# A two-layer streaming encoder on eight cores: the second layer's input norm moves into the first layer's tail, and the attention's exp and mask become one instruction each

## The chip, the cores and the metric

The kernel runs on all 8 cores of one Trainium2 chip, the same program on each. Core c takes prompt stream c mod 4; cores 0 to 3 take the first half of its 4096 rows and cores 4 to 7 the second half, and each core also takes one of 8 sample streams. No core talks to another. The metric is the device time of the slowest core. Engine names: PE is TensorE, DVE is VectorE, ACT is ScalarE, POOL is GpSimd, SP is SyncE, which here only issues DMAs. Each engine works through its own queue in order.

## The reference, cut to what matters

Layer A is a gated recurrent block, layer B is sliding-window attention with learned sinks. Cut to the formulas:

```python
def a_layer(x, ...):
    u = rms_norm(x, norm_g) @ w_in
    xb, gate = u[..., :D_RNN], u[..., D_RNN:]
    xc, conv_new = causal_conv(xb, conv_hist, conv_w, conv_b)     # width 4
    h, h_last = rglru(xc, h0, wa, ba, wx, bx, lam)                # h[t] = a[t] h[t-1] + b[t]
    return x + (h * jax.nn.silu(gate)) @ w_out, conv_new, h_last
def shared_kv(x, kv_norm, w_kv, k_norm):
    u = rms_norm(x, kv_norm) @ w_kv                               # k (normalized) and v, 2 heads of 64
def b_layer(x, ...):                                              # 16 query heads of 64
    q, gate = split(rms_norm(x, norm_g) @ w_in); q = rms_norm(q, q_norm) / 8
    s = q k^T - slope * dist                                      # own chunk and two chunks before
    p = exp(s - m) / (sum(exp(s - m)) + exp(sink - m))
    return x + ((p v) * jax.nn.silu(gate)) @ w_out
```

The model width is 1024. Both norms that read layer A's output (kv_norm and layer B's norm) share one normalization; their gains are folded into the weights.

## The kernel before, in words

Work goes by tiles of 128 rows. A core first runs 15 prefix tiles through a light phase A, which only carries the recurrent state (on cores 0 to 3 on zeros); then come 17 main tiles (the first is a halo tile that only needs K and V), and last a sample tile of 16 rows. `phaseA` is layer A on one tile, `phaseB` is K, V and layer B on one tile.

Phase A: load X, normalize it (`rms_to_T`: square with a sum on ACT, a power on POOL, a scaling on DVE, eight transposes on PE into PT0, a copy back on ACT), 64 matmuls with WinA into PA, copy them to XB, 64 more into PB for the gate (tanh on ACT, then the product SG on DVE), the convolution as 32 DVE steps of 128x128 (8 TENSOR_SCALAR, then 24 SCALAR_TENSOR_TENSOR), two gate products (WGA into PA, WGX into PB) with 16 tanh of 128x128, exp, exp and square root on ACT, a multiply on POOL, 8 scans on DVE that carry the state through HC, the product HG, 16 matmuls with WoutA into PA, and the residual add X1 = X + PA on DVE. X has one buffer, so the next tile's load waits for that add.

Phase B: normalize X1 (the same `rms_to_T`, with tiles SMB, BB_[0] and BB_[1]), 8 matmuls with Wkv into PD, the K chain on DVE (copy, square, sum, a power on POOL, KOUT, KD), two transposes of KD, then 64 matmuls with WinB into PC for the queries, their norm (square, PE sums into PD, Ln and Exp on ACT, product QN on DVE), 16 matmuls of 512 columns with WinB into PC for the gate (tanh, product SGB), then four attention steps. A step is, for each of two blocks (keys of the tile before, keys of this tile): 4 score matmuls into one bank of PC, exp of 128x512 on ACT into PeT, multiplication with a mask table (EA or EB) on POOL into PTt; then 8 matmuls with VA into PD and four DVE instructions (SMO, reciprocal, two products). After the four steps: 8 transposes, a copy OGT, 16 matmuls with WoutB into PC, the add X1 + PC, and the store of y.

What sets the order: both phases are Python generators that emit instructions and stop at each `yield`. `run_streams` puts phase B of tile i and phase A of tile i+1 side by side and always advances the one whose last emitted step has the earlier estimated end (`_est`, from simple costs by engine and size); the engines' queues hold the instructions in the order of emission. Phase B is listed first, so it is emitted first at the start of a pair. The helper `op` adds semaphore waits from the buffers that are read and written; an instruction that waits holds up all behind it on its engine. DMAs of both phases go through SP's queue, in order of emission. All instructions stand on the helper's line L64 in the profile, so groups go by tile names. The calls that use it are `run_streams` at the end of `build` and this loop:

```python
    for i in range(len(tiles)):
        gens = [phaseB(tiles[i])]
        if i + 1 < len(tiles):
            gens.append(phaseA(tiles[i + 1]))
        run_streams(gens)
```

Of the kernel before, what the change touches and what calls it, by code (L numbers as in the profile page):

```python
# [6 lines left out]
F32 = mybir.dt.float32  # L7
# [5 lines left out]
D = 1024  # L13
# [175 lines left out]
def build(seq=SEQ):  # L189
# [50 lines left out]
    IDF, bIDF = sb("IDF", [128, 128], F32)  # L240
    IDB, bIDB = sb("IDB", [128, 128], BF16)
    BON, bBON = sb("BON", [128, 128], BF16)
    EA, bEA = sb("EA", [128, N_HEADS, 128], BF16)
    EB, bEB = sb("EB", [128, N_HEADS, 128], BF16)
    PVT, bPVT = sb("PVT", [128, 120], F32)
    C8, bC8 = sb("C8", [128, NCH], F32)
    CH, bCH = sb("CH", [128, NCH], F32)
# [98 lines left out]
    op("act", [bSINKE, bMNEG], [bSINKE],  # L346
       lambda e: e.activation(SINKE[:, :], SINKE[:, :], AF.Exp, bias=MNEG[:, 0:1]))

    for (E_, bE_, dcol, mcol, Tt) in ((EA, bEA, 0, 256, T[3]), (EB, bEB, 128, 384, T[4])):
        for h0 in range(0, N_HEADS, 8):  # L350
            for h in range(h0, h0 + 8):
                slope = float(2.0 ** (-8.0 * (h + 1) / N_HEADS))
                op("act", [T[2][1]], [Tt[1]],
                   lambda e, h=h, h0=h0, slope=slope, Tt=Tt, dcol=dcol: e.activation(
                       v3(Tt[0])[:, h - h0, :], T[2][0][:, dcol:dcol + 128], AF.Exp, scale=-slope))
            op("dve", [T[2][1], Tt[1]], [bE_],
               lambda e, E_=E_, h0=h0, Tt=Tt, mcol=mcol: e.tensor_tensor(
                   E_[:, h0:h0 + 8, :], v3(Tt[0]),
                   T[2][0][:, mcol:mcol + 128].unsqueeze(1).to_broadcast([128, 8, 128]), ALU.mult))
# [63 lines left out]
    def rms_to_T(Xsrc, bXsrc, SM_, bSM, XNb, XTb):  # L423
        XN, bXN = XNb
        XT_, bXT = XTb
        op("act", [bXsrc], [bXN, bSM],
           lambda e: e.activation(XN[:, :], Xsrc[:, :], AF.Square, accum_out=SM_[:, 0:1]))
        op("dve", [bSM], [bSM],
           lambda e: e.tensor_scalar(SM_[:, 1:2], SM_[:, 0:1], 1.0 / D, EPS, ALU.mult, ALU.add))
        op("pool", [bSM, bCONSTS], [bSM],  # L430
           lambda e: e.tensor_tensor(SM_[:, 2:3], SM_[:, 1:2], CONSTS[:, 1:2], ALU.pow))
        op("dve", [bXsrc, bSM], [bXN],
           lambda e: e.tensor_scalar(XN[:, :], Xsrc[:, :], SM_[:, 2:3], None, ALU.mult))
        yield
# [30 lines left out]
    def phaseA(tp):  # L465
# [155 lines left out]
            yield  # L621
        op("dve", [bXt, bP0], [bX1c], lambda e: e.tensor_tensor(X1c[:, :], Xt[:, :], P0[:, :], ALU.add))
        yield

    def phaseB(tp):
        nv = tp["nv"]
# [1 line left out]
        K2t, bK2l, VAt, bVAl = tp["K2"], tp["bK2"], tp["VA"], tp["bVA"]  # L628
        cur, prev, kmcol = tp["cur"], tp["prev"], tp["kmcol"]
        so = tp["state_out"]  # L630
        yield from rms_to_T(X1c, bX1c, SMB, bSMB, BB_[0], BB_[1])
        X1T3 = v3(BB_[1][0])
        bX1T = BB_[1][1]
        yield
        for kc in range(NCH):
            op("pe", [bX1T, bWkv], [bPD],
               lambda e, kc=kc: e.matmul(PD[:, 0:256], X1T3[:, kc, :], Wkv[:, kc, :], start=(kc == 0), stop=(kc == NCH - 1)),
# [70 lines left out]
        for step in range(4):  # L708
            kvh, hf = step // 2, step % 2
            PeT, bPe = TB[2 + step % 2]  # L710
            PTt, bPTt = BB_[4 + step % 2]
            SMO_, bSMO = SMO[step % 2]
            blocks = ((prev, 0, bPC0, EA), (cur, 1, bPC1, EB))
            for (slot, bank, bBank, E_) in blocks:
                for j in range(4):
                    hh = kvh * 8 + hf * 4 + j
                    oc, par = hh // 2, hh % 2
                    op("pe", [bK2l[slot], bQN], [bBank],
                       lambda e, slot=slot, bank=bank, j=j, oc=oc, par=par, kvh=kvh: e.matmul(
                           PC[:, bank * 512 + j * 128:bank * 512 + (j + 1) * 128], K2t[:, slot, kvh, par, :],  # L720
                           QN3[:, oc, :], start=True, stop=True),
                       inc=(j == 3))
                op("act", [bBank, bMNEG], [bPe],
                   lambda e, bank=bank, PeT=PeT: e.activation(PeT[:, bank * 512:(bank + 1) * 512],
                                                              PC[:, bank * 512:(bank + 1) * 512], AF.Exp, bias=MNEG[:, 0:1]))
                h0 = kvh * 8 + hf * 4
                op("pool", [bPe, bEA, bEB], [bPTt],
                   lambda e, bank=bank, PeT=PeT, PTt=PTt, E_=E_, h0=h0: e.tensor_tensor(
                       PTt[:, bank * 512:(bank + 1) * 512].rearrange("p (j q) -> p j q", j=4),
                       PeT[:, bank * 512:(bank + 1) * 512].rearrange("p (j q) -> p j q", j=4),  # L730
                       E_[:, h0:h0 + 4, :], ALU.mult))
                yield
            for j in range(4):
                op("pe", [bPTt, bVAl[prev]], [bPD],
                   lambda e, j=j, PTt=PTt, kvh=kvh: e.matmul(PD[:, j * 65:(j + 1) * 65], PTt[:, j * 128:(j + 1) * 128],
                                                             VAt[:, prev, kvh, :], start=True, stop=False), inc=False)
                op("pe", [bPTt, bVAl[cur]], [bPD],
                   lambda e, j=j, PTt=PTt, kvh=kvh: e.matmul(PD[:, j * 65:(j + 1) * 65], PTt[:, 512 + j * 128:512 + (j + 1) * 128],
                                                             VAt[:, cur, kvh, :], start=False, stop=True), inc=(j == 3))
            yield  # L740
            O3 = PD[:, 0:260].rearrange("p (j e) -> p j e", e=65)
            h0 = kvh * 8 + hf * 4
            op("dve", [bPD, bSINKE], [bSMO],
               lambda e, O3=O3, SMO_=SMO_, h0=h0: e.tensor_tensor(
                   SMO_[:, 0:4].unsqueeze(2), O3[:, :, 64:65], SINKE[:, h0:h0 + 4].unsqueeze(2), ALU.add))
# [51 lines left out]
    def sample_hist(XBt, bXB):
# [158 lines left out]
```

How the kernel before makes its waits and increments, by code:

```python
    def _waits(self, e, reads, writes):  # L100
        need = {}
        deps = []
        for b in reads:
            if b.w is not None:
                deps.append(b.w)
        for b in writes:
            if b.w is not None:
                deps.append(b.w)
            deps.extend(b.r.values())
        for key, sem, val in deps:
            if key == ("e", "pe") and e == "pe":
                continue
            if key not in need or need[key][1] < val:
                need[key] = (sem, val)
        for key, (sem, val) in need.items():
            if self.waited[e].get(key, -1) >= val:
                continue
            self.eng[e].wait_ge(sem, val)
            self.waited[e][key] = val
# [41 lines left out]
    def dma(self, q, out, in_, reads, writes, **kw):  # L161
        fin = self._est(q, reads, writes, 2500.0)
        self._waits(q, reads, writes)
        slot = self.dcnt[q] % self.NSLOT
        use = self.dcnt[q] // self.NSLOT
        key = ("d", q, slot)
        sem = self.dsem[q][slot]
        if use > 0 and self.waited[q].get(key, -1) < 16 * use:
            self.eng[q].wait_ge(sem, 16 * use)
            self.waited[q][key] = 16 * use
        self.eng[q].dma_start(out=out, in_=in_, **kw).then_inc(sem, 16)
        self.ninst += 1
        self.dcnt[q] += 1
        tok = (key, sem, 16 * (use + 1))
        self.tfin[(tok[0], tok[2])] = fin
        self._record(tok, reads, writes)
```

## Time and profile before

| | |
|---|---|
| median of 3 runs | 2255.09 us (2254.01 to 2256.16) |
| the profiled execution's own time | 2255.48 us |
| its span, slowest core (core 1) | 2254.1 us |
| spans of the 8 cores | 2238.1 to 2254.1 us |
| busy on that core: PE, DVE, ACT, POOL | 880.7, 1014.0, 810.0, 246.1 us |
| mean granted TensorE clock on that core | 0.661 |

The span is the time from the first to the last instruction on the core; the run's time is 1.4 us longer. The busy shares are averages over the whole span. A pair of phases (phase B of a tile beside phase A of the next) shows as one period of the timeline; the residual add X<-X,PA marks its end. In timeline rows a bracket says how long the engine sat idle before the row and what released it.

### The profile page before, as it was taken

The numbers are of one execution on the slowest core, as the hardware profiler recorded it, in microseconds if no ns is written. First come the engines' busy times: TensorE is split into PE (matmuls) and PEld (weight loads), VectorE is DVE, ScalarE is ACT, GpSimd is POOL, SyncE is SP. The second block draws the span as 40 slices with busy tenths as digits, with TensorE's granted clock in tenths as the row PEclk, the third lists the DMA queues.
The fourth block names the chain that finished last, engine by engine and source line by source line (L and its number), as shares of the span: only waits on it lengthen the run. The fifth ranks groups of instructions, "written<-read, shape, count | busy, mean of one in ns | idle before, by whom it ended". The sixth has DMA issues, their size and how long they took to land.

```text
span 2254.1 us, 24788 instructions; the slowest of 8 cores (2238.1 to 2254.1 us)
## 1 busy us (share of the span) xinstructions
PE 880.7 (39%) x8089; PEld 652.6 (29%) x8089; DVE 1014.0 (45%) x2206; ACT 810.0 (36%) x1293; POOL 246.1 (11%) x226
## 2 busy tenths in 40 slices
PE   0111123223222254463453453554554554543534
PEld 0101123223222232342332332332332432432422
DVE  2254455655643334434445435435435435435341
ACT  2123444455432323424424433333333333334232
POOL 0000000000000002102112112112112112112021
PEclk9955556566556576665776676676676776765766
DMA  3433310000000000000000000000000000000100
GB/s 86 114 105 110 121 57 19 19 10 19 10 1 0 10 10 19 1 19 19 1 19 19 1 19 19 1 19 9 11 19 0 20 19 1 20 20 1 14 10 2
DMA packets 28215, 56.16 MB, mean 25 GB/s; under 512 B 11231, under 2 KB 15735, under 8 KB 28087
## 3 DMA queue, kind: packets, MB, share of 16 engines
q1 hardware_dynamic: 28087, 54.57, 8.1%
q8 instruction: 65, 1.06, 0.2%
q14 instruction: 63, 0.52, 0.1%
HBM read 45.93 MB, written 8.75 MB: 24 GB/s over the span
## 4 chain that ended last, share of the span: by engine, by line
PE 27%; DVE 26%; ACT 20%; issue 11%; DMA 10%; POOL 4%; DVEq 1%; ACTq 0%; SPq 0%; another core or an unknown queue 0%; POOLq 0%
DVE TA L64 16%; PE PA L64 12%; PE PC L64 10%; ACT TA L64 8%; ACT TB L64 4%; DVE TB L64 3%; ACT L64 3%; ACT BA L64 3%; DMA X<-xp 3%; PE PB L64 2%; DMA TA<-w_in_b 2%; PE PT L64 2%; POOL TA L64 2%; POOL BB L64 2%; DVE BA L64 2%
## 5 line engine op out<-in xcount | busy, mean ns | idle before, releaser
L64 DVE SCALAR_TENSOR_TENSOR TA<-XB,PVT,TA 128x128 f32<-128x128 f32 x600 | 237.1, 395 | 60.3 <-DVE TA L64 1.4
L64 POOL TENSOR_TENSOR BB<-TB,EA 128x512 bf16<-128x512 f32 x68 | 87.9, 1293 | 695.3 <-ACT TB L64 695.3
L64 PE MATMUL PD<-VA,BB 128*128 128x65 bf16 x512 | 35.2, 229 | 311.3 <-POOL BB L64 311.3
L64 PE MATMUL PA<-BA,WinA 128*128 128x128 bf16 x1600 | 141.2, 262 | 28.7 <-ACT BA L64 28.7
L64 DVE SCALAR_TENSOR_TENSOR TA<-TA,PB 128x1024 f32<-128x1024 f32 x18 | 22.0, 1221 | 288.4 <-ACT TA L64 288.4
L64 ACT ACTIVATE BB<-PT 128x1024 bf16<-128x1024 bf16 x43 | 44.1, 1025 | 273.4 <-PE PT L64 273.4
L64 PE MATMUL PA<-WoutA,BA 128*128 128x512 bf16 x288 | 101.0, 514 | 96.7 <-DVE SMO L64 59.2
L64 PEld LDWEIGHTS PA<-BA,WinA 128*128 128x128 bf16 x1600 | 128.3, 121 | 34.4 <-issue 34.4
L64 PE MATMUL PC<-WinB,BB 128*128 128x512 bf16 x272 | 101.7, 555 | 86.2 <-DVE BB L64 86.2
L64 PE MATMUL PA<-BA,WGA 128*128 128x128 bf16 x400 | 46.6, 308 | 222.4 <-ACT BA L64 222.4
L64 DVE TENSOR_TENSOR_SCAN TA<-TA,HC 128x128 f32<-128x128 f32 x192 | 120.1, 625 | 22.5 <-POOL TA L64 5.8
L64 ACT ACTIVATE TB<-PC,MNEG 128x512 f32<-128x512 f32 x136 | 93.0, 683 | 102.2 <-POOL BB L64 56.2
L64 ACT ACT_TABLE_LOAD x84 | 107.8, 1283 | 46.1 <-PE PA L64 14.6
L64 PEld LDWEIGHTS PD<-VA,BB 128*128 128x128 bf16 x512 | 27.3, 118 | 324.5 <-issue 324.5
L64 PEld LDWEIGHTS PA<-BA,WGA 128*128 128x128 bf16 x400 | 40.7, 142 | 227.9 <-issue 227.9
L64 POOL TENSOR_TENSOR SMB<-SMB,CONSTS 128x1 f32<-128x1 f32 x26 | 14.2, 545 | 772.3 <-DVE SMB L64 772.3
L64 DVE TENSOR_TENSOR SMO<-PD,SINKE 128x4 f32<-128x4 f32 x68 | 10.8, 159 | 189.0 <-PE PD L64 189.0
L64 DVE TENSOR_SCALAR TA<-XB,PVT 128x128 f32<-128x128 f32 x200 | 69.2, 346 | 57.5 <-ACT XB L64 38.2
L64 PE MATMUL PT<-IDB,BB 128*128 128x128 bf16 x344 | 37.3, 273 | 140.1 <-DVE BB L64 130.6
L64 ACT ACTIVATE TA<-PA,BAH 128x128 f32<-128x128 f32 x200 | 73.9, 369 | 43.9 <-PE PA L64 28.8
L64 POOL TENSOR_TENSOR BB<-TB,EB 128x512 bf16<-128x512 f32 x68 | 78.3, 1152 | 96.8 <-ACT TB L64 96.8
L64 PE MATMUL PC<-BB,K 128*128 128x128 bf16 x512 | 64.1, 291 | 42.9 <-DVE TB L64 42.9
(141 smaller groups left out, 2049.9 us busy)
## 6 DMA issues: line engine op xcount, KB each, us to landing
X<-xp SPq DMA_DIRECT2D x17, 512.0 KB, 4.0
TA<-w_in_b SPq DMA_DIRECT2D x16, 512.0 KB, 3.6
yp<-X SPq DMA_DIRECT2D x16, 512.0 KB, 2.9
X<-xpre SPq DMA_DIRECT2D x15, 512.0 KB, 3.3
TB<-w_in_a SPq DMA_DIRECT2D x8, 512.0 KB, 5.8
TA<-w_in_a SPq DMA_DIRECT2D x8, 512.0 KB, 3.7
TA<-w_out_a SPq DMA_DIRECT2D x8, 512.0 KB, 3.2
TA<-w_out_b SPq DMA_DIRECT2D x8, 512.0 KB, 3.4
```

The lines of the kernel that those rows point to most:

```text
L64: return f(*a, **kw)
```

## The change

Three edits. First, the normalization of X1 leaves the head of phase B and is emitted at the end of phase A, with a small tile of its own (SMX), phase A's XN as scratch, and a result tile that alternates between BB_[1] and a new X1T2; phase B reads that tile and later puts OGT into it. Second, in each attention step the two exps of 128x512 become one of 128x1024 that waits for both banks of PC, and the two mask multiplications become one of 128x1024. Third, for that the two mask tables EA and EB become one, EAB.

```diff
+        yield from rms_to_T(X1c, bX1c, SMX, bSMX, bs["XN"], tp["X1T"])
+        yield
 
     def phaseB(tp):
...
-        yield from rms_to_T(X1c, bX1c, SMB, bSMB, BB_[0], BB_[1])
-        X1T3 = v3(BB_[1][0])
-        bX1T = BB_[1][1]
-        yield
+        X1T3 = v3(tp["X1T"][0])
+        bX1T = tp["X1T"][1]
...
-            blocks = ((prev, 0, bPC0, EA), (cur, 1, bPC1, EB))
-            for (slot, bank, bBank, E_) in blocks:
+            blocks = ((prev, 0, bPC0), (cur, 1, bPC1))
+            for (slot, bank, bBank) in blocks:
...
-                op("act", [bBank, bMNEG], [bPe],
-                   lambda e, bank=bank, PeT=PeT: e.activation(PeT[:, bank * 512:(bank + 1) * 512],
-                                                              PC[:, bank * 512:(bank + 1) * 512], AF.Exp, bias=MNEG[:, 0:1]))
-                h0 = kvh * 8 + hf * 4
-                op("pool", [bPe, bEA, bEB], [bPTt],
...
-                yield
+            op("act", [bPC0, bPC1, bMNEG], [bPe],
+               lambda e, PeT=PeT: e.activation(PeT[:, :], PC[:, :], AF.Exp, bias=MNEG[:, 0:1]))
+            h0 = kvh * 8 + hf * 4
+            op("pool", [bPe, bEAB], [bPTt],
+               lambda e, PeT=PeT, PTt=PTt, h0=h0: e.tensor_tensor(
+                   PTt[:, :].rearrange("p (b j q) -> p b j q", b=2, j=4),
+                   PeT[:, :].rearrange("p (b j q) -> p b j q", b=2, j=4),
+                   EAB[:, :, h0:h0 + 4, :], ALU.mult))
+            yield
...
-        OGT, bOGT = BB_[1]
+        OGT, bOGT = tp["X1T"]
...
+            X1T=(BB_[1] if j % 2 == 0 else X1T2),
```

Since the emission order comes from estimated ends, the edits also reorder instructions that they do not touch. DVE at the start of a steady pair, before; SMB and BB are the norm of X1, SMA and BA that of X, COPY to KD is the K chain:

```order
L64 TENSOR_TENSOR X_1<-X_1,PC 128x1024
L64 TENSOR_SCALAR SMB<-SMB 128x1
L64 TENSOR_SCALAR BB<-X_0,SMB 128x1024
L64 TENSOR_SCALAR SMA<-SMA 128x1
L64 TENSOR_SCALAR BA<-X,SMA 128x1024
L64 COPY TB<-PD 128x256
L64 TENSOR_TENSOR TB<-TB 128x128
L64 TENSOR_REDUCE SMK<-TB 128x2
L64 TENSOR_SCALAR SMK<-SMK 128x2
L64 TENSOR_TENSOR TB<-TB,SMK 128x128
L64 TENSOR_TENSOR KOUT<-TB,GK 128x128
L64 TENSOR_TENSOR KD<-KOUT,GQ 128x256
```

The same place on DVE in the changed kernel:

```order
L64 TENSOR_TENSOR X_0<-X,PA 128x1024
L64 TENSOR_SCALAR SMX<-SMX 128x1
L64 TENSOR_SCALAR BA<-X_0,SMX 128x1024
L64 COPY TB<-PD 128x256
L64 TENSOR_TENSOR TB<-TB 128x128
L64 TENSOR_REDUCE SMK<-TB 128x2
L64 TENSOR_SCALAR SMK<-SMK 128x2
L64 TENSOR_TENSOR TB<-TB,SMK 128x128
L64 TENSOR_TENSOR KOUT<-TB,GK 128x128
L64 TENSOR_SCALAR SMA<-SMA 128x1
L64 TENSOR_SCALAR BA<-X,SMA 128x1024
L64 TENSOR_TENSOR KD<-KOUT,GQ 128x256
```

The norm of X1 stands first in both; the norm of X has gone from ahead of the K chain to near its end. On PE the transposes of KD, which stood behind the first 16 WinA matmuls, now stand ahead of X's transposes.

DVE in the middle of a pair, before; TA<-TA,PB is phase A's SG, BB<-PC,TB is QN, TB<-TB,PC is SGB, and the rows with XB are the convolution:

```order
L64 SCALAR_TENSOR_TENSOR TA<-TA,PB 128x1024
L64 TENSOR_TENSOR BB<-PC,TB 128x1024
L64 TENSOR_SCALAR TA<-XB,PVT 128x128 x8
L64 SCALAR_TENSOR_TENSOR TA<-XB,PVT,TA 128x128 x8
L64 SCALAR_TENSOR_TENSOR TB<-TB,PC 128x1024
L64 SCALAR_TENSOR_TENSOR TA<-XB,PVT,TA 128x128 x16
L64 TENSOR_TENSOR SMO<-PD,SINKE 128x4
```

And in the changed kernel:

```order
L64 TENSOR_TENSOR BB<-PC,TB 128x1024
L64 SCALAR_TENSOR_TENSOR TA<-TA,PB 128x1024
L64 SCALAR_TENSOR_TENSOR TB<-TB,PC 128x1024
L64 TENSOR_SCALAR TA<-XB,PVT 128x128 x8
L64 SCALAR_TENSOR_TENSOR TA<-XB,PVT,TA 128x128 x12
L64 TENSOR_TENSOR SMO<-PD,SINKE 128x4
L64 RECIPROCAL SMO<-SMO 128x4
```

SGB has moved ahead of the whole convolution, and the first step's four SMO instructions stand inside it. On PE the last 16 of PB's 64 matmuls now stand between the two halves of the 16 with 512 columns that SGB needs.

PE at the end of a pair, before; PT<-IDB,BB are the transposes of phase B's output in the third row and of X1 in the last:

```order
L64 MATMUL PD<-VA,BB 128x65 x8
L64 MATMUL PA<-WoutA,BA 128x512 x8
L64 MATMUL PT<-IDB,BB 128x128 x8
L64 MATMUL PA<-WoutA,BA 128x512 x8
L64 MATMUL PC<-WoutB,BB 128x512 x16
L64 MATMUL PT<-IDB,BB 128x128 x8
```

And in the changed kernel:

```order
L64 MATMUL PD<-VA,BB 128x65 x8
L64 MATMUL PT<-IDB,BB 128x128 x8
L64 MATMUL PC<-WoutB,X1T 128x512 x16
L64 MATMUL PA<-WoutA,BA 128x512 x16
L64 MATMUL PT<-IDB,BA 128x128 x8
L64 MATMUL PD<-Wkv,BB 128x256 x8
```

WoutB has moved ahead of WoutA. On DVE phase B's add, X1 + PC, now stands after four of the eight scans instead of after phase A's residual add, and on SP the store of y, which waits for it, is still ahead of the load of the next X.

## Rows read from the trace of the kernel before

**Rows 1.** The page, busy time of each engine (share of the span, instructions).

```profile
PE 880.7 (39%) x8089; PEld 652.6 (29%) x8089; DVE 1014.0 (45%) x2206; ACT 810.0 (36%) x1293; POOL 246.1 (11%) x226
```

**Rows 2.** Timeline of DVE, residual adds: start, duration, instruction, count, idle before.

```profile
799.67 1.22 DVE L64 TENSOR_TENSOR X<-X,PA 128x1024 f32<-128x1024 f32 x1 [5.62 <-PE PA L64]
...
1144.62 1.22 DVE L64 TENSOR_TENSOR X<-X,PA 128x1024 f32<-128x1024 f32 x1 [4.89 <-PE PA L64]
...
1229.68 1.22 DVE L64 TENSOR_TENSOR X<-X,PA 128x1024 f32<-128x1024 f32 x1 [5.15 <-PE PA L64]
...
2184.42 1.22 DVE L64 TENSOR_TENSOR X<-X,PA 128x1024 f32<-128x1024 f32 x1 [7.60 <-PE PA L64]
```

**Rows 3.** Timeline of PE, one pair: Wkv, X's transposes, WinA, PB, WGA.

```profile
1152.91 1.87 PE L64 MATMUL PD<-Wkv,BB 128*128 128x256 bf16 x8 [1.32 <-ACT BB L64]
1157.73 1.01 PE L64 MATMUL PT<-IDB,BA 128*128 128x128 bf16 x8 [2.95 <-DVE BA L64]
1160.00 1.86 PE L64 MATMUL PA<-BA,WinA 128*128 128x128 bf16 x16 [1.27 <-ACT BA L64]
...
1168.62 1.95 PE L64 MATMUL PB<-BA,WinA 128*128 128x128 bf16 x32
...
1197.37 1.86 PE L64 MATMUL PA<-BA,WGA 128*128 128x128 bf16 x16 [3.90 <-ACT BA L64]
```

**Rows 4.** Timeline of DVE, convolution, a step's last small instruction, scans.

```profile
1178.91 3.52 DVE L64 TENSOR_SCALAR TA<-XB,PVT 128x128 f32<-128x128 f32 x8
...
1187.27 8.69 DVE L64 SCALAR_TENSOR_TENSOR TA<-XB,PVT,TA 128x128 f32<-128x128 f32 x16
...
1196.95 0.43 DVE L64 SCALAR_TENSOR_TENSOR BB<-TB 128x256 bf16<-128x256 f32 x1
...
1215.27 6.45 DVE L64 TENSOR_TENSOR_SCAN TA<-TA,HC 128x128 f32<-128x128 f32 x8
```

**Rows 5.** Timeline of ACT, X's square and the two copies of K.

```profile
1154.62 1.06 ACT L64 ACTIVATE BA<-X 128x1024 bf16<-128x1024 f32 x1 [1.85 <-DMA X<-xp]
...
1162.18 0.85 ACT L64 ACTIVATE K<-PT 64x256 bf16<-64x256 bf16 x2 [2.32 <-PE PT L64]
```

**Rows 6.** Chain of waits, phase B's add and X's load: start, us, what.

```profile
1148.00 1.23 DVE X L64
1150.12 4.42 DMA X<-xp
```

**Rows 7.** Timeline of DVE, the scaling of X and the K chain's ends.

```profile
1156.83 0.75 DVE L64 TENSOR_SCALAR BA<-X,SMA 128x1024 bf16<-128x1024 f32 x1 [0.80 <-POOL SMA L64]
1157.50 0.42 DVE L64 COPY TB<-PD 128x256 f32<-128x256 f32 x1
...
1161.07 0.43 DVE L64 TENSOR_TENSOR KD<-KOUT,GQ 128x256 bf16<-128x256 f32 x1 [0.46 <-DVE KOUT L64]
```

**Rows 8.** Timeline of ACT, table loads, first Ln, gate tanh; first row a prefix tile.

```profile
682.90 1.28 ACT L64 ACT_TABLE_LOAD   x1 [2.53 <-PE PB L64]
...
1170.93 0.69 ACT L64 ACTIVATE TB<-PD,EPS_T 128x512 f32<-128x512 f32 x1 [0.98 <-PE PD L64]
...
1174.15 1.28 ACT L64 ACT_TABLE_LOAD   x1
1175.45 1.02 ACT L64 ACTIVATE TA<-PB 128x1024 f32<-128x1024 f32 x1
```

**Rows 9.** Timeline of PE, 16 matmuls of 512 columns after a pause and without.

```profile
1179.15 5.68 PE L64 MATMUL PC<-WinB,BB 128*128 128x512 bf16 x16 [5.21 <-DVE BB L64]
...
1229.34 3.62 PE L64 MATMUL PC<-WoutB,BB 128*128 128x512 bf16 x16
```

**Rows 10.** Timeline of all engines, a DVE product beside a POOL multiply.

```profile
1212.72 2.34 POOL L64 TENSOR_TENSOR TA<-TA 128x1024 f32<-128x1024 f32 x1 [1.31 <-DVE SMO L64]
...
1213.44 1.90 DVE L64 SCALAR_TENSOR_TENSOR BB<-TB 128x256 bf16<-128x256 f32 x1
```

**Rows 11.** Timeline of ACT, the second half's exp of the first attention step.

```profile
1190.11 0.69 ACT L64 ACTIVATE TB<-PC,MNEG 128x512 f32<-128x512 f32 x1 [1.45 <-POOL BB L64]
```

More of the change, by code:

```diff
@@ L242, in build @@
     BON, bBON = sb("BON", [128, 128], BF16)
-    EA, bEA = sb("EA", [128, N_HEADS, 128], BF16)
-    EB, bEB = sb("EB", [128, N_HEADS, 128], BF16)
+    EAB, bEAB = sb("EAB", [128, 2, N_HEADS, 128], BF16)
+    bEA = bEB = bEAB
     PVT, bPVT = sb("PVT", [128, 120], F32)
@@ L260, in build @@
     KM, bKM = sb("KM", [128, 3], F32)
+    SMX, bSMX = sb("SMX", [128, 8], F32)
+    X1T2 = sb("X1T2", [128, D], BF16)
     EPS_T, bEPS = sb("EPS_T", [128, 1], F32)
@@ L347, in build @@
        lambda e: e.activation(SINKE[:, :], SINKE[:, :], AF.Exp, bias=MNEG[:, 0:1]))
-    for (E_, bE_, dcol, mcol, Tt) in ((EA, bEA, 0, 256, T[3]), (EB, bEB, 128, 384, T[4])):
+    for (E_, bE_, dcol, mcol, Tt) in ((EAB[:, 0], bEA, 0, 256, T[3]), (EAB[:, 1], bEB, 128, 384, T[4])):
         for h0 in range(0, N_HEADS, 8):
@@ L722, in phaseB @@
                        inc=(j == 3))
-                op("act", [bBank, bMNEG], [bPe],
-                   lambda e, bank=bank, PeT=PeT: e.activation(PeT[:, bank * 512:(bank + 1) * 512],
-                                                              PC[:, bank * 512:(bank + 1) * 512], AF.Exp, bias=MNEG[:, 0:1]))
-                h0 = kvh * 8 + hf * 4
-                op("pool", [bPe, bEA, bEB], [bPTt],
[L728 to L731, printed above, removed]
-                yield
+            op("act", [bPC0, bPC1, bMNEG], [bPe],
[7 more added lines that the diff above has]
+            yield
             for j in range(4):
@@ L802, in build @@
         Hprev=((lambda c: PVT[:, 88 + c:89 + c]), bPVT), X1=X1[sc], carry=False, bs=BS0, XBn=XBS[0], idx=-1, dep=None,
+        X1T=(BB_[1] if sc == 0 else X1T2),
         K2=K2S, bK2=bK2Ss, VA=VAS, bVA=bVASs, cur=1, prev=0, kmcol=1, hist_init=sample_hist,
```

## The prediction

> **What bounds the kernel now.** I read the page first: on the slowest core no engine is busy more than 45% of the span [rows 1], so the time is a chain of waits, not an engine's work. Then I read VectorE's timeline for one instruction that comes once per tile, the residual add that ends phase A (X<-X,PA). It stands 17 times from tile 1 to the sample tile; first and last are 1384.75 us apart, so 16 pairs "phase B of tile i beside phase A of tile i+1" take 86.5 us each, and a steady one takes 1229.68 - 1144.62 = 85.06 us [rows 2]. The rest of the span, about 870 us, is setup and the prefix tiles, which the change leaves alone.
>
> Within a pair the chain of waits runs through phase A: the state carried from tile to tile is in it, and there is one X buffer. Its load goes out only after the add. Phase B fills gaps; it costs time where its instructions stand ahead of phase A's in an engine's queue. So the question is how the new emission order lays the two phases in the queues. I count from the start of the residual add (t = 0 at 1144.62) in four legs: to the convolution's first instruction (34.29 us, at 1178.91); from there to the first gate product (18.46, at 1197.37); to the first scan (17.90, at 1215.27); to the next add (14.41) [rows 2, 3, 4].
>
> **The change part by part.**
>
> **Leg 1, add to convolution.** The norm of X1 stood at the head of phase B, which is emitted first, so on VectorE it was already ahead of the norm of the next X. Moving it into phase A's tail changes nothing by itself. What changes is what follows it: VectorE now has the whole K chain (copy to KOUT) ahead of the scaling of X, and TensorE has the K transposes ahead of X's. Step by step:
> - The add is 1.2 us; a norm from its square to the first product that reads it takes 1160.00 - 1154.62 = 5.4 [rows 3, 5]. So Wkv starts at 6.7, takes 1.9 [rows 3], and the copy from PD starts at 8.7. The load of X takes 4.4 us once its queue is free [rows 6]; it and X's square are hidden behind this.
> - From the copy to the end of KD took 1157.50 to 1161.50, 4.0 us, 0.46 of it idle before KD [rows 7]. The scaling of X now lies between KOUT and KD; from the end of X's square (1155.68) to the end of its scaling (1157.58) took 1.9 [rows 5, 7]. Its square is long done, so 4.0 - 0.5 + 1.9 = 5.4: KD ends at 14.1.
> - From KD's end to the end of the two K copies took 1.5 [rows 5, 7]; then 0.15 to TensorE and 1.0 for X's transposes [rows 3]: TensorE starts on the WinA and WinB products at 16.8. Before it was 15.4.
> - Those products took 1160.00 to 1168.62, 8.6 us [rows 3]: done at 25.4, in either mixture.
> - ScalarE's copy of XB (1.0), then Ln. The last table before was Sqrt's, and the exponentials of phase B that used to come between no longer do, so a table load stands in front of Ln: 1.28. In the trace a load waits with the instruction it serves (2.53 us idle for PB, then the load) [rows 8]. The two Ln and Exp took 1170.93 to 1174.15, 3.2 us [rows 8]; the query scaling, of the add's shape, takes 1.2 as it does: queries ready at 32.3.
> - Now VectorE has the query scaling, then the A gate product, then the B gate product, and only then the convolution. Before, the B gate product stood after 16 of the convolution's 32 steps, so the 16 products of the B gate ran under the convolution. Those 16 took 5.7 us after a pause, and WoutB's 16 of the same shape 3.6 without one [rows 9]. Eight of them now precede the last 16 PB products (0.9): PB is done at 35.1, the tanh table (1.28) and tanh (1.0) end at 37.5, the A gate product (1.2 again) at 38.7, the B gate tanh at 38.6, its product at 39.9 [rows 8]. The convolution starts at 40.0.
>
> That is 5.7 later. Bounds: 4.2 where both table loads run ahead of their waits; 7.8 where the 16 products take the 5.7.
>
> **The skill on table loads.** Here the load from 1174.15 takes 1.28 us and the tanh behind it starts at 1175.45, 0.02 after its end [rows 8]. The Trainium skill (ScalarE: Activation LUTs, What ACT_TABLE_LOAD costs) adds a drain of about 1380 ns to each switch. No such gap shows in these rows; by that rule two loads on this path would make 1.4 us more each, an estimate of some 45 us over 16 pairs.
>
> **Leg 2, convolution.** Of the 18.46, the B gate product (1.2) leaves. Four small instructions of attention step 0 come in, after 20 of 32 steps: they took 1195.96 to 1197.38, 1.4 us [rows 4]. GpSimd's masks fall into this leg, as before, but as two of 1024 columns where there were two of 512. While GpSimd runs, a VectorE instruction with two inputs waits for its end: one of 256 columns took 1.90 instead of 0.43 beside a 2.34 us GpSimd multiply [rows 4, 10]. Before, the last 16 steps took 8.69 where the first 8 took 3.52, so 7.0 without masks and some 1.5 for them [rows 4]. A mask of 1024 columns is as wide as that multiply, so now the second costs 1.9, and the first between 0 (it may lie beside the eight one-input steps) and 1.9; I take 0.9. 18.46 - 1.2 + 1.4 - 1.5 + 2.8 = 20.0: 1.5 later (0.6 to 2.5).
>
> **The batched exp and mask themselves.** The two halves did not overlap before: the second exp waited 1.45 us for the first half's mask, because both write one buffer [rows 11]. One exp of 1024 (1.0, as a tanh) for two of 0.69 saves 0.4 on ScalarE, while scores now wait for both banks; both are within 0.5 us a step and only the tail feels them. The Trainium skill speaks against the change here (Perfetto Trace Analysis, Optimizing Scalar/DVE Operations): where ScalarE and VectorE are not saturated, breaking instructions up may let work complete sooner. That would hold if the halves ran side by side; the wait in [rows 11] says they did not, so by the rule the loss would be some 1 us a step, by the row none.
>
> **Leg 3, gates to scan.** ScalarE does 16 tanh, two exp, a table load and Sqrt in a row; phase B puts two exps of 1.0 between, as it had three or four of 0.69. I take 0 (-0.6 to +0.8).
>
> **Leg 4, scan to add.** The scan loses the two masks that ran beside it (about -1.5) and WoutA the eight transposes between its halves (-1.0, as X's eight took [rows 3]). But phase B's final add (1.2) now stands after four of eight scans and waits for WoutB, ahead of WoutA on TensorE, 3.6 to 5.7 us long from about 1.5 us before the first scan: a wait of 0 to 1.7. The sum is -1.3 to +0.4; with TensorE idle ahead of WoutB the wait is likelier, and I take -0.1.
>
> **Sum.** 5.7 + 1.5 + 0 - 0.1 = 7.1 us a pair, 16 pairs: 114. The first pair has only K and V in phase B and pays the 1.4 of the K chain; the last tile alone gains and loses under 2. The profiled execution took 2255.48 us (span 2254.1), 0.4 above the median of the runs: 2255.1 + 115 = 2370 us, 5% slower.
>
> **The rivals.**
> - **Faster.** Before, the load of X stood in SP's queue behind the store of y, which waited for WoutB and phase B's add: it started at 1150.12, 4.3 us after X's last reader ended at 1145.84 [rows 2, 6]. Behind that add itself (end 1149.22) it started 0.9 later. Now phase B's add is emitted earlier, and the load can start 0.9 after its last reader. With WoutA no longer split that is up to 3.4 + 1.0 = 4.4 us a pair, 70 in all: 2185. It decides only if X's arrival sets the first product, that is if the K chain runs fast enough to start products before 15.4; [rows 3, 5, 7] give 16.8. 6%.
> - **No change.** Phase B runs earlier now, so what leg 1 loses returns as shorter waits in legs 2 to 4: 2255. It would need 7 us back, and phase A's own instructions from the first convolution step on have few waits to give. 4%.
> - **A larger loss.** TensorE, idle more often, does the B gate and WoutB at its slow pace throughout (2.1 and 1 us), and the last phase B step ends after Sqrt, so TI waits (0.8): 11 us a pair, 2432. Sixteen products took 1.86 us after a pause where 32 took 1.95 without one [rows 3]. 15%.
> - A loss between 5 and 65 us, with the convolution starting near 37: 6%.
>
> **How the numbers follow.** The forecast has 69%. The legs' bounds would give 2.9 to 11.5 us a pair if all fell one way; I take 3.9 to 10 and so 2319 to 2418. Two runs of this kernel differ by 0.1% and I call 0.2% no change. Faster 6%, same 4%, slower 90%.
>
> **What would show it.** A pitch of about 92 us between residual adds; products 16.8 us after the add, behind the K transposes; a table load in front of Ln; the convolution 40 us after the add with VectorE idle before the B gate product; one convolution step of about 2.3 us per pair; phase B's add among the scans. I am wrong if the convolution starts by 35, or if the legs after it shrink by what the first one loses.

## The result, and the profile after

The changed kernel took 2362.9 us (median of 8 runs, 2359.5 to 2366.9) where the kernel before took 2255.2 (8 runs): a ratio of 1.0474, 95% interval 1.0457 to 1.0490. The forecast was 2370 us. The profiled execution took 2367.0 us, span 2365.7 on core 6, 111.6 more than the span before. Its page, the line that answers to [rows 1]:

```profile
PE 882.2 (37%) x8037; PEld 670.8 (28%) x8089; DVE 994.3 (42%) x2206; ACT 790.9 (33%) x1225; POOL 224.8 (10%) x158
```

DVE, ACT and POOL are each about 20 us less busy, and the kernel is slower: still a chain of waits. VectorE's timeline, the residual adds as in [rows 2] and, between two of them, what answers to [rows 4, 7]:

```profile
808.62 1.22 DVE L64 TENSOR_TENSOR X<-X,PA 128x1024 f32<-128x1024 f32 x1 [6.04 <-PE PA L64]
...
1177.85 1.22 DVE L64 TENSOR_TENSOR X<-X,PA 128x1024 f32<-128x1024 f32 x1 [5.49 <-PE PA L64]
...
1190.57 0.75 DVE L64 TENSOR_SCALAR BA<-X,SMA 128x1024 bf16<-128x1024 f32 x1 [0.80 <-POOL SMA L64]
1191.23 0.42 DVE L64 TENSOR_TENSOR KD<-KOUT,GQ 128x256 bf16<-128x256 f32 x1
...
1208.11 1.23 DVE L64 TENSOR_TENSOR BB<-PC,TB 128x1024 bf16<-128x1024 f32 x1 [15.98 <-ACT TB L64]
1215.52 1.22 DVE L64 SCALAR_TENSOR_TENSOR TA<-TA,PB 128x1024 f32<-128x1024 f32 x1 [6.18 <-ACT TA L64]
1216.66 1.21 DVE L64 SCALAR_TENSOR_TENSOR TB<-TB,PC 128x1024 f32<-128x1024 f32 x1
1217.79 5.48 DVE L64 TENSOR_SCALAR TA<-XB,PVT 128x128 f32<-128x128 f32 x8
1223.38 7.13 DVE L64 SCALAR_TENSOR_TENSOR TA<-XB,PVT,TA 128x128 f32<-128x128 f32 x12
...
1231.85 5.36 DVE L64 SCALAR_TENSOR_TENSOR TA<-XB,PVT,TA 128x128 f32<-128x128 f32 x12
...
1256.26 2.25 DVE L64 TENSOR_TENSOR_SCAN TA<-TA,HC 128x128 f32<-128x128 f32 x4 [2.85 <-POOL TA L64]
1259.83 1.22 DVE L64 TENSOR_TENSOR X<-X,PC 128x1024 f32<-128x1024 f32 x1 [1.32 <-PE PC L64]
1260.97 2.24 DVE L64 TENSOR_TENSOR_SCAN TA<-TA,HC 128x128 f32<-128x128 f32 x4
...
1270.05 1.22 DVE L64 TENSOR_TENSOR X<-X,PA 128x1024 f32<-128x1024 f32 x1 [5.44 <-PE PA L64]
...
2296.49 1.22 DVE L64 TENSOR_TENSOR X<-X,PA 128x1024 f32<-128x1024 f32 x1 [6.39 <-PE PA L64]
```

The 16 pairs take 2296.49 - 808.62 = 1487.87 us where they took 1384.75 [rows 2]: 103.1 of the 111.6, or 6.4 a pair. The pair shown takes 1270.05 - 1177.85 = 92.20 us, 7.1 more than the 85.06 of [rows 2]. Of the rest 6.3 lie in the first pair (808.62 - 733.05 = 75.57 from the halo tile's add to the next, 799.67 - 730.38 = 69.29 before), 2.2 in the prefix and the end. TensorE's timeline in the same pair, answering to [rows 3] (one of WoutB's 16 matmuls is missing from the trace):

```profile
1191.80 0.37 PE L64 MATMUL PT<-IDB,KD 128*128 128x128 bf16 x2 [5.58 <-DVE KD L64]
1193.26 1.01 PE L64 MATMUL PT<-IDB,BA 128*128 128x128 bf16 x8 [1.09 <-ACT K L64]
1194.07 2.95 PE L64 MATMUL PC<-X1T,WinB 128*128 128x128 bf16 x32
...
1205.65 0.38 PE L64 MATMUL PD<-BB,BON 128*128 128x512 bf16 x1 [3.27 <-ACT TB L64]
1205.86 4.46 PE L64 MATMUL PB<-BA,WinA 128*128 128x128 bf16 x48
1210.38 1.67 PE L64 MATMUL PC<-WinB,X1T 128*128 128x512 bf16 x7
1211.89 1.06 PE L64 MATMUL PB<-BA,WinA 128*128 128x128 bf16 x16
...
1238.62 1.87 PE L64 MATMUL PA<-BA,WGA 128*128 128x128 bf16 x16 [5.62 <-ACT BA L64]
...
1255.07 4.65 PE L64 MATMUL PC<-WoutB,X1T 128*128 128x512 bf16 x15 [1.64 <-ACT X1T L64]
```

And ScalarE's, answering to [rows 8]:

```profile
1203.52 1.28 ACT L64 ACT_TABLE_LOAD   x1
1204.82 0.69 ACT L64 ACTIVATE TB<-PD,EPS_T 128x512 f32<-128x512 f32 x1
...
1213.03 1.28 ACT L64 ACT_TABLE_LOAD   x1 [5.02 <-PE PB L64]
1214.32 1.02 ACT L64 ACTIVATE TA<-PB 128x1024 f32<-128x1024 f32 x1
```

The legs of all kernels, read in the same way: medians over the 16 pairs on the slowest core of each profiled run, products and convolution counted from the residual add, us. A median passes over irregular pairs, the mean pair has them in; the most irregular is the last, which stands beside the sample tile (94.8 us before, 102.2 changed, 92.0 in run 4).

| kernel | products | convolution (leg 1) | leg 2 | leg 3 | leg 4 | mean pair | time |
|---|---|---|---|---|---|---|---|
| before | 14.8 | 34.1 | 18.9 | 17.9 | 14.4 | 86.5 | 2255 |
| changed | 16.0 | 39.8 | 20.8 | 17.6 | 14.0 | 93.0 | 2363 |
| 1 norm alone | 16.1 | 39.9 | 20.3 | 17.9 | 11.2 | 90.6 | 2329 |
| 2 batching alone | 11.9 | 31.4 | 19.2 | 22.2 | 12.5 | 86.4 | 2255 |
| 3 X first | 11.8 | 31.4 | 19.2 | 22.2 | 12.5 | 86.5 | 2257 |
| 4 both tables ahead | 16.0 | 37.2 | 20.8 | 17.5 | 15.7 | 90.9 | 2330 |
| 5 gate held | 16.1 | 36.9 | 18.8 | 22.3 | 11.3 | 90.0 | 2316 |
| 6 add held | 16.1 | 40.4 | 20.8 | 17.5 | 9.9 | 89.6 | 2312 |
| 7 reordered | 11.8 | 31.4 | 19.3 | 19.2 | 11.7 | 82.1 | 2184 |
| 8 Ln ahead | 16.1 | 38.4 | 20.8 | 17.5 | 15.6 | 92.6 | 2358 |
| 9 reordered, tanh | 11.8 | 31.4 | 19.2 | 19.0 | 11.1 | 82.1 | 2182 |
| 10 reordered, halves | 11.8 | 32.1 | 19.4 | 23.9 | 9.9 | 86.2 | 2249 |
| 11 tables and add | 16.0 | 37.2 | 20.8 | 17.5 | 9.9 | 86.0 | 2260 |

### The profile page after: what moved, and what is told of

It is laid out like the page before. It is cut to its first block, busy times and chain, and to the rows that moved or that the text cites. A ratio compares the mean times of both kernels' runs of the same rounds, so it can differ in the third digit from the quotient of the medians.

```text
span 2365.7 us, 24419 instructions; the slowest of 8 cores (2349.9 to 2365.7 us)
## 1 busy us (share of the span) xinstructions
PE 882.2 (37%) x8037; PEld 670.8 (28%) x8089; DVE 994.3 (42%) x2206; ACT 790.9 (33%) x1225; POOL 224.8 (10%) x158
## 4 chain that ended last, share of the span: by engine, by line
DVE 28%; PE 27%; ACT 19%; issue 13%; DMA 7%; POOL 4%; DVEq 1%; ACTq 0%; SPq 0%; POOLq 0%; another core or an unknown queue 0%
DVE TA L64 17%; PE PC L64 9%; PE PA L64 9%; ACT TA L64 7%; DVE TB L64 5%; PE PB L64 5%; ACT L64 4%; DMA TA<-w_in_b 3%; ACT TB L64 3%; PE PD L64 2%; PE PT L64 2%; POOL BB L64 2%; ACT BA L64 2%; DVE BA L64 2%; DVEq L118 1%
## 5 line engine op out<-in xcount | busy, mean ns | idle before, releaser
L64 POOL TENSOR_TENSOR BB<-TB,EAB 128x1024 bf16<-128x1024 f32 x68 | 144.3, 2123 | 847.3 <-ACT TB L64 747.5
L64 ACT ACTIVATE BA<-X 128x1024 bf16<-128x1024 f32 x43 | 45.3, 1053 | 351.8 <-DVE X L64 307.6
L64 DVE TENSOR_TENSOR BB<-PC,TB 128x1024 bf16<-128x1024 f32 x17 | 20.8, 1225 | 262.9 <-ACT TB L64 262.9
L64 DVE TENSOR_SCALAR TA<-XB,PVT 128x128 f32<-128x128 f32 x200 | 99.7, 499 | 55.8 <-ACT XB L64 36.8
L64 ACT ACTIVATE TB<-PC,MNEG 128x1024 f32<-128x1024 f32 x68 | 75.3, 1108 | 134.5 <-PE PC L64 134.5
L64 DVE TENSOR_TENSOR_SCAN TA<-TA,HC 128x128 f32<-128x128 f32 x192 | 92.7, 483 | 63.5 <-POOL TA L64 48.4
L64 PE MATMUL PT<-IDB,BA 128*128 128x128 bf16 x344 | 40.5, 290 | 183.8 <-DVE BA L64 165.1
L64 PE MATMUL PB<-BA,WinA 128*128 128x128 bf16 x1152 | 94.1, 258 | 0.0
L64 PEld LDWEIGHTS PB<-BA,WinA 128*128 128x128 bf16 x1152 | 91.2, 120 | 5.8
L64 PEld LDWEIGHTS PA<-WoutA,BA 128*128 128x128 bf16 x288 | 34.0, 123 | 186.4 <-issue 174.3
L64 PEld LDWEIGHTS PT<-IDB,BA 128*128 128x128 bf16 x344 | 30.7, 129 | 196.9 <-issue 196.9
L64 ACT ACTIVATE TA<-PA,BAH 128x128 f32<-128x128 f32 x200 | 73.5, 367 | 37.2 <-PE PA L64 20.9
```

Source lines behind the costliest of these rows:

```text
L64: return f(*a, **kw)
```

## The experiments

**1 and 2: each part alone.** In the first the changed kernel gets the two exps and masks back; the second is the kernel before with the batching alone.

```diff
-            op("act", [bPC0, bPC1, bMNEG], [bPe], ... PC[:, :], AF.Exp
+                op("act", [bBank, bMNEG], [bPe], ... PC[:, bank * 512:(bank + 1) * 512], AF.Exp
```

> The changed kernel with each attention step's exp and mask split in two again, so only the norm of X1 has moved. Its emission order in the first leg (add to convolution) is that of the changed kernel: X's norm behind the K chain, B gate product ahead of the convolution. Theory (the emission order costs the time, the instructions themselves do not): about as slow as the full change, 2355 us (2335 to 2375), convolution again some 40 us after the residual add. Rival (the wider exp and mask cost the time, by longer steps and longer holds of VectorE): near 2255 us, convolution at about 34 us.

> The kernel before with one exp and one mask of 1024 columns per step; the norm of X1 stays in phase B. Its first leg has the order of before. Theory (order): first leg no longer than before (34.3 us) and perhaps 3 us shorter, since phase B's add and store now come before phase A's add and no longer hold the load of X; three instead of two attention steps stand ahead of the scans (about 4 us more in the third leg), the last leg 2 to 3 us shorter: 2235 us (2210 to 2262). Rival (the wider exp and mask cost the time): 2330 us or more.

Norm alone: 2329.3 us, 1.0329 (1.0310 to 1.0349). Direction as the theory had it, but below its interval. Batching alone: 2255.2, 0.9984 (0.9969 to 0.9999), inside its interval, but without the 20 us that the theory hoped for: leg 1 is 2.7 us shorter and leg 4 1.9, leg 3 4.3 longer. So the moved norm makes the new leg 1 by itself, and the batching, worth nothing alone, costs 34 us on top of it, in leg 4.

**3: X first.** The whole change, with phase B's K chain held in the emission until phase A has emitted the norm of X. Held generators let the other go on:

```diff
+            elif r < 0.0:
+                times[j] = max(times) + 1.0
...
+        while tp["with"] is not None and not EVENTS.get(("xt", tp["with"])):
+            yield "blocked"
         Ksq, bKsq = TB[0]
```

> The changed kernel with all its edits; phase B is only held back, at emission, from its K chain until phase A has emitted the norm of its X. By the estimates that follow from it, the whole first leg then has the order of before (A gate product, query scaling, 16 convolution steps, B gate product, 16 steps). Theory (order): the loss is gone, first products 12 to 13 us after the residual add, convolution at 31 to 33 us, 2240 us (2215 to 2265). Rival (the moved norm and the wide instructions cost the time wherever they stand): 2340 to 2365 us.

2256.7 us, 0.9999 (0.9990 to 1.0009). All three edits are in it, and the loss is gone; leg 1 is even 2.7 us shorter than before and leg 4 1.9. Leg 3, 4.3 longer, gives that back. ScalarE's timeline in this kernel, and POOL's at the same place:

```profile
1473.09 1.28 ACT L64 ACT_TABLE_LOAD   x1
1474.39 1.15 ACT L64 ACTIVATE TA<-TA,CONSTS 128x1024 f32<-128x1024 f32 x1
1475.56 1.28 ACT L64 ACT_TABLE_LOAD   x1
1476.85 1.12 ACT L64 ACTIVATE TB<-PC,MNEG 128x1024 f32<-128x1024 f32 x1
```

```profile
1478.23 2.12 POOL L64 TENSOR_TENSOR BB<-TB,EAB 128x1024 bf16<-128x1024 f32 x1 [6.51 <-ACT TB L64]
1480.31 2.34 POOL L64 TENSOR_TENSOR TA<-TA 128x1024 f32<-128x1024 f32 x1
```

The square root ends at 1475.54; the multiply that needs it starts at 1480.31, since the last step's mask stands ahead of it and waits for a table load and an exp.

**4: both tables loaded ahead**, by a Ln of one column at the head of phase B and a tanh behind the Exp of the query norm.

```diff
+        op("act", [bCONSTS], [bPRE], lambda e: e.activation(PRE[:, 0:1], CONSTS[:, 0:1], AF.Ln))
...
+        op("act", [bCONSTS], [bPRE], lambda e: e.activation(PRE[:, 1:2], CONSTS[:, 0:1], AF.Tanh))
         QN, bQN = BB_[2]
```

> The changed kernel with two tiny activations added (128x1): an Ln at the start of phase B and a tanh right behind the Exp of the query norm, so that both table loads run while ScalarE is idle. Order otherwise the same. Theory: the Ln's load lies on the path with its full 1.28 us, the tanh's with about 0.75 (then the products of the B gate end last): 2.0 us a pair, 2330 us (2318 to 2345). Rival (the loads are hidden beside other waits): 2363 us.

2329.6 us, 1.0322 (1.0307 to 1.0338), as expected, but in part by luck. The convolution starts 2.6 us earlier; leg 4 grows by 1.7. The fifteen pairs ahead of the last gained 1.6 us each and not 2.0; 10.2 of the 33.9 us that the sixteen gained come from the last pair alone (102.2 to 92.0), and there the emission order changed too: VectorE has the A gate product ahead of the B gate product, where the changed kernel has it behind.

**5: the gate product held** until 16 convolution steps are emitted, the K chain left ahead.

```diff
+        while tp["with"] is not None and not EVENTS.get(("conv16", tp["with"])):
+            yield "blocked"
         SGB, bSGB = TB[1]
```

> The changed kernel, with phase B's gate tanh and gate product held in the emission until 16 of phase A's 32 convolution steps stand in VectorE's queue, as they stood before the change; the K chain keeps its new place. Nothing is left out. Main theory: the loss comes from the K chain and its transposes ahead of the norm of X (products 16.0 us after the add) and from what follows them (PB's last 16 matmuls behind the first 8 of phase B's gate, the table load in front of Ln); the gate product ahead of the convolution is only the last 1.2 us of it. So the convolution starts near 38.8 instead of 39.8, and the gate product returns inside the convolution: no gain, 2355 to 2385 us. Rival: the gate product ahead of the convolution is the main loss; with it held the convolution starts near 35 and the time falls to about 2290 us.

2316.1 us, 1.0275 (1.0258 to 1.0292): between the theories, and the first was wrong that nothing would be gained. Leg 1 is 2.9 shorter, not 1.0; leg 2 is 2.0 and leg 4 2.7 shorter, leg 3 4.7 longer. Besides the gate product's 1.2 the load in front of Ln is gone: the held steps end so late that an exp follows the square root and leaves a table with Ln loaded. ScalarE's timeline in this kernel, then TensorE's:

```profile
1326.41 1.28 ACT L64 ACT_TABLE_LOAD   x1
1327.71 1.11 ACT L64 ACTIVATE TB<-PC,MNEG 128x1024 f32<-128x1024 f32 x1
...
1370.45 0.68 ACT L64 ACTIVATE TB<-PD,EPS_T 128x512 f32<-128x512 f32 x1
```

```profile
1371.27 0.38 PE L64 MATMUL PD<-BB,BON 128*128 128x512 bf16 x1 [1.63 <-ACT TB L64]
1371.48 2.84 PE L64 MATMUL PB<-BA,WinA 128*128 128x128 bf16 x48
```

PB's 48 matmuls take 2.84 us behind a pause of 1.63, against 4.46 behind 3.27 above. The load in front of Ln holds TensorE too: the second sum into PD waits for the first Ln, and PB stands behind it.

**6: the add held** until phase A's HG is emitted, so that the scans stay together.

```diff
+        while b_held(tp, "hg"):
+            yield "blocked"
         op("dve", [bX1c, bPC], [bX1c, bPC0, bPC1],
```

> The changed kernel, with phase B's final add (X1 + PC) held in the emission until phase A's product HG stands in VectorE's queue; so the 8 scans are not split and the add doesn't wait for WoutB among them. Nothing is left out. Moving the norm alone took 11.2 us from scan to add where the changed kernel takes 14.0, and its scans were not split. Theory: the split scans are the whole of that difference, 2 to 2.5 us a pair come back, 2327 us (2315 to 2345). Rival: the difference comes from elsewhere (the last step's work ahead of the scans), and the time stays at 2363.

2312.1 us, 1.0257 (1.0242 to 1.0273): more gained than expected. Leg 4 falls by 4.0 us, more than the 2.7 by which it was longer than in run 1, where the eight scans run without a break; so scans split by an add that waits for WoutB account for what the batching cost on top of the norm.

**8 and 11: one table alone, and tables with the add held.** The edits are those above.

> The changed kernel, with one addition: a Ln of one column at the head of phase B, so that the Ln table is loaded there and not between the copy of XB and the first Ln; the load in front of the gate tanh stays. Nothing is left out. Theory: this load costs more than its 1.28 us, because the second of the two sums into PD waits for the first Ln, PB's last 48 products stand behind that sum, and TensorE, after the longer pause, does them at its slow pace (4.46 us instead of 2.84 in the run with the gate product held, where the load was gone): the gate tanh 2.1 us earlier, the convolution near 38.0 instead of 39.8, 1.8 us a pair, 2334 us (2322 to 2348). Rival: only the 1.28 us, 2342 us, with PB at its slow pace.

2358.0 us, 1.0463 (1.0433 to 1.0492): a miss. PB runs at 2.84 in most pairs, as the theory said; the convolution's 38.4 lies between its 38.0 and the 38.5 of the rival. But leg 4 took 1.6 back, as in run 4, and the 5 us that are left come from the last pair (95.9 for 102.2). A window of this kernel over WoutB (PEclk is the granted clock):

```profile
core 5: us, PE busy (x) PEld busy (x) DVE busy (x) ACT busy (x) POOL busy (x), PEclk, DMA share, GB/s
1434.00:1441.00 7.00, 6.21 (x16) 2.16 (x16) 1.93 (x4) 0.58 (x1) 2.21 (x1) 0.57 0.00 0
```

The granted clock is 0.57 while WoutB runs; in the changed kernel it was higher at this place (15 of the 16 matmuls are in the trace; all 16 took about 5.0):

```profile
core 6: us, PE busy (x) PEld busy (x) DVE busy (x) ACT busy (x) POOL busy (x), PEclk, DMA share, GB/s
1254.00:1260.00 6.00, 4.65 (x15) 1.83 (x16) 2.10 (x5) 0.55 (x1) 2.15 (x1) 0.70 0.00 0
```

That WoutB's pace is what lengthens leg 4 shows inside run 4, where it changes from pair to pair: behind 16 matmuls in 5.04 us, at a granted clock of 0.72, phase B's add waited 1.32 us, and behind 16 in 6.53, at 0.56, it waited 2.8; leg 4 is 13.6 to 14.0 us in the quick pairs and 15.7 to 16.3 in the slow ones.

> The changed kernel with both tables loaded ahead and with phase B's add held behind HG, the edits of two earlier runs together. Nothing is left out. In the runs that loaded a table ahead, leg 4 grew by 1.6 us (13.95 to 15.6) while the convolution came 1.4 to 2.6 us earlier; WoutB's 16 matmuls took 6.2 to 6.5 us there where the changed kernel needed about 5. Theory: the gain of leg 1 was lost because the scans wait for phase B's add and so for WoutB, at TensorE's slow pace; with the add behind HG nothing in leg 4 waits for WoutB's end but WoutA, so the convolution's 2.6 us stay: 86.1 us a pair, 2270 us (2255 to 2288). Rival: the slow pace costs leg 4 its 1.6 us all the same, through WoutA: 2296 us or more.

2260.3 us, 0.9999 (0.9968 to 1.0031), inside the interval. WoutB still takes 6.42 in the pair shown (5.0 to 6.5 over the pairs), but WoutA, behind it, waits for phase A's product HG and no scan waits for either:

```profile
1399.46 6.42 PE L64 MATMUL PC<-WoutB,X1T 128*128 128x512 bf16 x16 [1.26 <-ACT X1T L64]
1407.18 3.61 PE L64 MATMUL PA<-WoutA,BA 128*128 128x512 bf16 x16 [1.29 <-DVE BA L64]
```

So two small edits, two table loads and one held add, return the whole loss with the K chain and the gate product left where the change put them (12.9 of the 111 us in the sixteen pairs lie in the last one).

**7, 9 and 10: a better order.** X first and the add held, and besides the third step's exp between the two groups of gate tanh, the last step's exp ahead of the square root, phase A's last gate products ahead of the SMO instructions, WoutB ahead of WoutA, and a Ln of one column behind the copy of X's transposes. They take eight holds and the Ln; what each is worth was not taken apart. One hold:

```diff
+        while a_held(tp, "b3"):
+            yield "blocked"
         op("act", [bLA], [bA2], ...
```

> A version that should beat both kernels. The changed kernel with phase B's K chain held until the norm of X is emitted (as in the run that restored the time before), and besides: the third step's scores stand ahead of WGX, its exp between the two groups of gate tanh, the last step's exp ahead of phase A's exp and square root (so no table is loaded twice around the square root), phase A's last two gate products ahead of the SMO instructions of the third and of the last step, phase B's add behind HG, WoutB ahead of WoutA, and a Ln of one column behind the copy of X's transposes so that its table is loaded while ScalarE waits. Nothing is left out. By the legs of the earlier runs: 31.4 to the convolution, 19.2 to the gate products, 18.9 to the scan, 11.8 to the add, 81.3 us a pair against 85.4 before: 2190 us (2165 to 2225). Rival: what the order gives leg 3 and leg 4 is given back by the last step's products, which the scan now waits for, and the time stays at 2255.

2184.0 us, 0.9689 (0.9675 to 0.9704): 3.1% faster than the kernel before, as expected. ScalarE's timeline, to be held against run 3's:

```profile
1426.33 1.11 ACT L64 ACTIVATE TB<-PC,MNEG 128x1024 f32<-128x1024 f32 x1
1427.73 3.59 ACT L64 ACTIVATE TA<-PB,BXH 128x128 f32<-128x128 f32 x8 [0.30 <-PE PB L64]
1431.22 1.11 ACT L64 ACTIVATE TB<-PC,MNEG 128x1024 f32<-128x1024 f32 x1
...
1434.44 1.28 ACT L64 ACT_TABLE_LOAD   x1
```

Both exps stand between phase A's work without a wait, and one table load is left at this place where run 3 has two.

> The reordered kernel that took 2184 us, with a tanh of one column behind the Exp of the query norm besides, so that the tanh table is loaded while ScalarE waits for PB. Nothing is left out. In the run with both tables loaded ahead on the changed kernel, the tanh's own part was some 0.8 to 1.3 us a pair. Theory: the load stands on the path here too (PB's last products end about 1.5 us before the gate tanh starts), 0.8 to 1.3 us a pair: 2167 us (2158 to 2176). Rival: TensorE's pace or the last step takes it back, 2184.

2181.9 us, 0.9680 (0.9653 to 0.9708): no gain, and no test of the theory. In the queue the added tanh came behind the real one. ScalarE's timeline shows that there was nothing to win either: the load starts as soon as Exp ends, with no idle time before it.

```profile
1470.33 1.06 ACT L64 ACTIVATE TB<-TB 128x1024 f32<-128x1024 f32 x1
1471.40 1.28 ACT L64 ACT_TABLE_LOAD   x1
...
1473.61 0.19 ACT L64 ACTIVATE PRE<-CONSTS 128x1 f32<-128x1 f32 x1
```

> The reordered kernel that took 2184 us with the exp and the mask of each attention step in two halves again, as before the change (the table stays one); everything else in the same order. Nothing is left out. It asks what the batching is worth once the order is good. Theory: in halves the second exp waits for the first half's mask, 4.2 us from first exp to last mask end where the batched pair takes 3.5, and phase A's tanh stand behind the second exp, so two steps in leg 3 cost about 1.2 us each: 2224 us (2195 to 2255). Rival: the halves lie in waits that are there anyway, 2184.

2248.7 us, 0.9970 (0.9940 to 0.9999): 65 us slower than the batched one, near the upper end of the theory's interval. Leg 3 is 4.7 us longer, leg 4 1.8 shorter. The order did not stay quite the same: WGA and four of phase A's tanh now stand between the halves of the second step. ScalarE's timeline shows the wait of [rows 11] in the third and the last step, now ahead of phase A's tanh and exp:

```profile
1449.67 0.69 ACT L64 ACTIVATE TB<-PC,MNEG 128x512 f32<-128x512 f32 x1 [1.51 <-POOL BB L64]
1450.26 3.58 ACT L64 ACTIVATE TA<-PB,BXH 128x128 f32<-128x128 f32 x8
...
1456.42 0.69 ACT L64 ACTIVATE TB<-PC,MNEG 128x512 f32<-128x512 f32 x1 [2.00 <-POOL BB L64]
```

The wait is of the program's making: `op` knows the two halves' output as one buffer (bPe), so the second exp waits for the mask that reads the first half. Halves in two buffers were not tried.

## Why the prediction was right

The mechanism, reordered queues and not the cost of the edits, is shown: run 3 keeps the edits and loses nothing, run 1 keeps the norm's move and most of the loss. The size came out 7 us low of the forecast, and two misses partly cancel in it. The pair shown lost 92.20 - 85.06 = 7.14 us, the 7.1 of the sum; but the sixteen lost 103 and not 114, because two pairs of the kernel before were long themselves (88.8 and 91.7 us) and lost 3.6 and 3.1, and the other fourteen lost 6.9 on average; and the first pair lost 4.9 more than charged. The profiled execution, 4 us above the median, is so only 3 low.

- **Leg 1** was to start the convolution 40.0 us after the add; it started 39.94 after. Two errors inside cancel. The products began at 16.2, not 16.8, and the queries were ready at 31.5, not 32.3. But PB's 48 matmuls ran at the slow pace, 4.46 us, so PB was done at 35.1 all the same. (The steps listed for the queries add up to 32.1, not 32.3, and 10 us a pair to 2416, not 2418.) The load in front of Ln was charged at 1.28; without it (run 8) the convolution starts 1.4 earlier in the median, so the size holds, though by another way than I had it: not only ScalarE is late, TensorE pauses longer and goes slower, and part of that is hidden, since in run 8, at the fast pace, it waits 0.79 for the queries.
- **The Trainium skill on table loads.** In the rows above, the Ln starts 0.02 us after the load ends, and the tanh 0.01 after. With both loads out of the path (run 4) the convolution starts 2.6 us earlier, about what two loads of 1.28 make. The drain that the Trainium skill states (ScalarE: Activation LUTs, What ACT_TABLE_LOAD costs) shows in neither.
- **Leg 2** was to be 20.0; it was 20.83 in this pair. I took 0.9 for the first mask, between 0 and 1.9; it cost all of it, eight one-input steps taking 5.48 instead of 3.52 [rows 4]. The second mask stretched twelve steps from 5.36 to 7.13.
- **Leg 3** was costed at nothing and is 17.64 (-0.26). **Leg 4** was to shrink by 0.1 and shrank by 0.6: WoutB held phase B's add for 1.32 us, within the 0 to 1.7. That the two savings there outweighed the split scans hid how dear these are: run 6 makes it 4 us in this leg.
- **The first pair** is the term that was mis-sized: charged 1.4, it lost 6.3. Nearly all of it is the K chain: the products start 742.62 - 730.38 = 12.2 us after the add before and 750.66 - 733.05 = 17.6 after, 5.4 later. TensorE's timelines, before and after:

```profile
742.62 1.86 PE L64 MATMUL PA<-BA,WinA 128*128 128x128 bf16 x16 [1.27 <-ACT BA L64]
```

```profile
750.66 6.18 PE L64 MATMUL PA<-BA,WinA 128*128 128x128 bf16 x64 [1.26 <-ACT BA L64]
```

  The 1.4 was 16.8 - 15.4, and 15.4 is from a pair whose X came late, behind the store of y. The halo tile stores no y, so before the change its pair had nothing of that wait, and the K chain showed in full.
- **The rivals.** The earlier load of X could be had (run 3: products at 11.8), but not with the K chain ahead, as the forecast said; and alone it is worth nothing, because leg 3 takes it back. TensorE's slow pace, a part of the larger loss, did come, at PB and in part at WoutB (granted clock 0.70) and not at the B gate.
- **The batched exp and mask** were said to matter within 0.5 us a step. In the order before that holds (run 2). In the better order it does not: run 10 makes it 65 us, 4 us a pair, in an order made for the batched step and with both halves in one buffer. What the Trainium skill says may help, smaller instructions (Perfetto Trace Analysis, Optimizing Scalar/DVE Operations), does not help here, for two reasons: the halves wait for each other, and phase A stands behind that wait.

Open: what sets TensorE's granted clock at WoutB. Its 16 matmuls took 5.0 us in some pairs of run 4 and 6.5 in others, and 6.2 in run 3, where no table is loaded ahead. Open too is whether the better order needs the moved norm: the kernel before was not reordered in this way.

## What to carry to other kernels

Where a scheduler emits from estimates, read the new order on every engine before costing an edit: here the edits were worth nothing or better, and what they reordered cost 5%. The order can be mended by holding single steps until the other stream has emitted what must come first; eight such holds and one early table load turned 1.047 into 0.969. An edit that measures as nothing in one order, like the batching, can be worth 3% in another that is made for it, so judge it again when the order is mended.

## What the hardware showed besides

- A GpSimd multiply stops VectorE's one-input instructions too: eight TENSOR_SCALAR of 128x128 took 5.48 us beside a mask of 2.12 us and 3.52 alone. The Trainium skill says so of VectorE instructions in its two-port modes, which it lists tensor_scalar as able to enter (SBUF — State Buffer, Who interferes with whom). The trace agrees, if these eight run in such a mode, which no run here shows.
- TensorE's pace behind a pause can cost as much as the pause. The same 48 matmuls, in the changed kernel and in run 8, as windows over them show (columns as in the windows of run 8; 0.66 and 1.00 are PEclk):

```profile
1205.50:1210.50 5.00, 4.80 (x50) 4.63 (x52) 1.23 (x1) 1.75 (x3) 0.00 (x0) 0.66 0.01 3
```

```profile
1386.20:1389.40 3.20, 3.06 (x49) 2.79 (x49) 0.66 (x1) 1.75 (x2) 0.00 (x0) 1.00 0.00 0
```

The granted clock is 0.66, between the levels of 1.2 and 2.4 GHz, after 3.27 us of idle time, and 1.00, the upper level, after 1.63. The length of the pause does not settle the pace: in run 1, behind the same pause of 3.05 us, the 48 matmuls took 4.47 us in one pair and 2.84 in the pair before it.
